# Feed-forward of a hybrid decoder layer: one token tile at a time, or four tiles as 512 moving columns

### Which function is being tuned?

```python
# D_MODEL 1024, SEQ 4096, 16 meta tokens, D_FF 2816, one layer
u = rms_norm(h, norm_mix_g)
proj = u @ w_in + b_in
y_attn = sliding_window_sink_attention(q, k, v, attn_sinks)      # window 128, 8 heads
y_rwkv = rwkv7_time_mix(p_rwkv, ...)                             # delta-rule state update
merged = gates[..., :D_MODEL] * (y_attn @ w_br_attn) + gates[..., D_MODEL:] * (y_rwkv @ w_br_rwkv)
h = h + merged @ w_o
f = rms_norm(h, norm_ffn_g)
h = h + (silu(f @ w_ffn_gate) * (f @ w_ffn_up)) @ w_ffn_down
return rms_norm(h, norm_final_g)[:, N_META:]
```

### What was edited?

The feed-forward now works by groups of four tiles. For each of the 22 hidden chunks, eight matmuls with 512 tokens as moving columns fill a whole PSUM bank for gate, eight another for up, and after all chunks come the down projections of the four tiles, two banks each, over three rotating banks. The elementwise work on a chunk is 128x512, as it was on four chunks of one tile. The four tiles of the first group are normed and transposed on TensorE ahead of the group; the tiles of every later group are normed during the chunks of the group before, and transposed by DMAs on SyncE's queue instead of on TensorE. The residual is read from h1scr a second time for the down projection, and the result is formed in place and stored from there. The mixer's two input weights and the first 1280 columns of the gate and up weights share the memory W1; these columns are fetched in ten DMAs when the mixer's loop comes to i = 31, after the last tile has read its input weights. The rest follows in sixteen DMAs at the start of the second phase. Waits that others imply are dropped, among them most of the lists at the ends of both phases.

```diff
+W1 = es0.enter_context(nc.sbuf_tensor("W1", [128, 20736], BF16))
+wgA = W1[:, 0:10240].rearrange("p (k n) -> p k n", k=8)
+wuA = W1[:, 10240:20480].rearrange("p (k n) -> p k n", k=8)
...
-    wqkv = sb("wqkv", [128, 8, 768], BF16)
-    wfm = sb("wfm", [128, 8, 1824], BF16)
+    wqkv = W1[:, 0:6144].rearrange("p (k n) -> p k n", k=8)
+    wfm = W1[:, 6144:20736].rearrange("p (k n) -> p k n", k=8)
...
     def m_pool(pool):
...
        for i in range(-2, 34):
+            n = i + 1
+            if n == 32:
+                t = pool.dma_start(out=wgA[:, :, 0:256], in_=w_fg.rearrange("(c p) n -> p c n", p=128)[:, :, 0:256])
+                t.then_inc(s_fp_wg0[n % 1], 16)
+                t = pool.dma_start(out=wuA[:, :, 0:256], in_=w_fu.rearrange("(c p) n -> p c n", p=128)[:, :, 0:256])
+                t.then_inc(s_fp_wu0[n % 1], 16)
...
+                t = pool.dma_start(out=wuA[:, :, 1024:1280], in_=w_fu.rearrange("(c p) n -> p c n", p=128)[:, :, 1024:1280])
+                t.then_inc(s_fp_wu4[n % 1], 16)
...
-    wg = sb("wg", [128, 8, DFF], BF16)
-    wu = sb("wu", [128, 8, DFF], BF16)
+    wgB = sb("wgB", [128, 8, 1536], BF16)
+    wuB = sb("wuB", [128, 8, 1536], BF16)
     wd = sb("wd", [128, NFC, D], BF16)
-    FG0, FU0, FG1, FU1, D0, D1 = [ps(i) for i in range(6)]
+    FG = [ps(0), ps(1)]
+    FU = [ps(2), ps(3)]
+    DD = [ps(4), ps(5), ps(6)]
...
+    fT = [sb("fT%d" % k, [128, 8, 512], BF16) for k in range(2)]
+    sil = [sb("sil%d" % k, [128, 512]) for k in range(2)]
+    junk = sil[1][:].bitcast(BF16)
+    aT = sb("aT", [128, NFC, 512], BF16)
...
     def f_pe(pe):
+        pe.wait_ge(s_f_identb, 16)
+        for n in range(1, 5):
+            pe.wait_ge(s_norm_dve, at(NORM_DVE, n, 1, "scale"))
+            if n >= 2:
+                pe.wait_ge(s_fcopy_act, n - 1)
+            for c in range(8):
+                t = pe.transpose(T[:, c * 128:(c + 1) * 128], xsb[:, c * 128:(c + 1) * 128], identb[:])
+            t.then_inc(s_fx_pe, 1)
+        for g in range(8):
+            if g == 0:
+                pe.wait_ge(s_fcopy_act, 4)
+            else:
+                pe.wait_ge(s_fT, 64 * g)
+            for c in range(NFC):
+                if g == 0 and c < 10 and c % 2 == 0:
+                    pe.wait_ge(s_fp_wg[c // 2], 16)
+                if g == 0 and c >= 10 and c % 2 == 0:
+                    pe.wait_ge(s_f_wgB[(c - 10) // 2], 16)
+                if g > 0 or c >= 2:
+                    pe.wait_ge(s_silu_dve, ch(g, c) - 2)
+                for kc in range(8):
+                    t = pe.matmul(FG[c % 2][:], wgate_of(kc, c), fT[g % 2][:, kc, :], start=(kc == 0), stop=(kc == 7))
+                t.then_inc(s_gu_pe, 1)
+                if g == 0 and c < 10 and c % 2 == 0:
+                    pe.wait_ge(s_fp_wu[c // 2], 16)
+                if g == 0 and c >= 10 and c % 2 == 0:
+                    pe.wait_ge(s_f_wuB[(c - 10) // 2], 16)
+                if g > 0 or c >= 2:
+                    pe.wait_ge(s_act_dve, ch(g, c) - 2)
+                for kc in range(8):
+                    t = pe.matmul(FU[c % 2][:], wup_of(kc, c), fT[g % 2][:, kc, :], start=(kc == 0), stop=(kc == 7))
+                t.then_inc(s_gu_pe, 1)
+            for j in range(4):
+                n = 4 * g + j + 1
+                for h in range(2):
+                    k = 2 * (n - 1) + h
+                    if j == 0 and h == 0:
+                        pe.wait_ge(s_act_dve, ch(g, 19))
+                    if k >= 3:
+                        m = (k - 3) // 2 + 1
+                        pe.wait_ge(s_down_dve, at(DOWN_DVE, m, 1, "h1" if (k - 3) % 2 else "h0"))
+                    for fc in range(NFC):
+                        if g == 0 and j == 0 and h == 0 and fc in WD_AT[0:4]:
+                            pe.wait_ge(s_f_wd[WD_AT.index(fc)], 16)
+                        if j == 0 and h == 0 and fc == 20:
+                            pe.wait_ge(s_act_dve, ch(g, 21))
+                        t = pe.matmul(DD[k % 3][:], aT[:, fc, j * 128:(j + 1) * 128], wd[:, fc, h * 512:(h + 1) * 512], start=(fc == 0), stop=(fc == NFC - 1))
+                    t.then_inc(s_dn_pe, 1)
...
     def f_act(act):
+        for n in range(1, 5):
+            act.wait_ge(s_hn[n % 2], dma_at(n, 1))
+            if n >= 2:
+                act.wait_ge(s_fx_pe, n - 1)
+            t = act.activation(out=xsb[:], in_=hn[n % 2][:], func=AF.Square, accum_out=st4[:, 0:1])
+            t.then_inc(s_norm_act, 1)
+            act.wait_ge(s_fx_pe, n)
+            t = act.activation(out=fT[0][:, :, (n - 1) * 128:n * 128], in_=v3(T[:], 128), func=AF.Copy)
+            t.then_inc(s_fcopy_act, 1)
+        for g in range(8):
+            for c in range(NFC):
+                act.wait_ge(s_gu_pe, gu(g, c, 0))
+                if g > 0 or c >= 2:
+                    act.wait_ge(s_act_dve, ch(g, c) - 2)
+                if g > 0 and c == 1:
+                    act.wait_ge(s_down_act, 4 * g)
+                t = act.activation(out=sil[c % 2][:], in_=FG[c % 2][:], func=AF.Tanh, scale=0.5)
+                t.then_inc(s_gu_act, 1)
+                if g < 7 and c in (3, 8, 13, 18):
+                    n = 4 * (g + 1) + (3, 8, 13, 18).index(c) + 1
+                    act.wait_ge(s_hn[n % 2], dma_at(n, 1))
+                    if n >= 6:
+                        act.wait_ge(s_fT, 16 * (n - 5))
+                    t = act.activation(out=xsb[:], in_=hn[n % 2][:], func=AF.Square, accum_out=st4[:, 0:1])
+                    t.then_inc(s_norm_act, 1)
+            for j in range(4):
+                n = 4 * g + j + 1
                 act.wait_ge(s_down_dve, at(DOWN_DVE, n, 1, "h1"))
                 if n >= 2:
+                    act.wait_ge(s_down_act, n - 1)
+                t = act.activation(out=junk, in_=hr[n % 3][:], func=AF.Square, accum_out=st4b[:, 0:1])
                 t.then_inc(s_down_act, 1)
...
     def f_dve(dve):
...
+        for g in range(8):
+            for c in range(NFC):
+                dve.wait_ge(s_gu_act, ch(g, c))
+                t = dve.scalar_tensor_tensor(out=sil[c % 2][:], in0=sil[c % 2][:], scalar=1.0, in1=FG[c % 2][:], op0=ALU.add, op1=ALU.mult)
+                t.then_inc(s_silu_dve, 1)
+                dve.wait_ge(s_gu_pe, gu(g, c, 1))
+                dve.wait_ge(s_silu_dve, ch(g, c))
+                if g > 0 and c == 0:
+                    dve.wait_ge(s_dn_pe, 8 * g)
+                t = dve.scalar_tensor_tensor(out=aT[:, c, :], in0=sil[c % 2][:], scalar=0.5, in1=FU[c % 2][:], op0=ALU.mult, op1=ALU.mult)
+                t.then_inc(s_act_dve, 1)
+                if g < 7 and c in (4, 9, 14, 19):
+                    n = 4 * (g + 1) + (4, 9, 14, 19).index(c) + 1
+                    dve.wait_ge(s_norm_act, n)
+                    t = dve.tensor_scalar(out=st4[:, 1:2], in0=st4[:, 0:1], scalar1=1.0 / D, scalar2=RMS_EPS, op0=ALU.mult, op1=ALU.add)
+                    t.then_inc(s_norm_dve, 1)
+                if g < 7 and c in (5, 10, 15, 20):
+                    n = 4 * (g + 1) + (5, 10, 15, 20).index(c) + 1
+                    dve.wait_ge(s_norm_pool, n)
+                    t = dve.scalar_tensor_tensor(out=xsb[:], in0=hn[n % 2][:], scalar=st4[:, 2:3], in1=grow[:], op0=ALU.mult, op1=ALU.mult)
+                    t.then_inc(s_norm_dve, 1)
+            for j in range(4):
+                n = 4 * g + j + 1
+                dve.wait_ge(s_dn_pe, 2 * n - 1)
+                dve.wait_ge(s_hr[n % 3], dma_at(n, 1, 3))
+                t = dve.tensor_tensor(out=hr[n % 3][:, 0:512], in0=DD[(2 * n - 2) % 3][:], in1=hr[n % 3][:, 0:512], op=ALU.add)
                 t.then_inc(s_down_dve, 1)
+                dve.wait_ge(s_dn_pe, 2 * n)
+                t = dve.tensor_tensor(out=hr[n % 3][:, 512:1024], in0=DD[(2 * n - 1) % 3][:], in1=hr[n % 3][:, 512:1024], op=ALU.add)
+                t.then_inc(s_down_dve, 1)
+                dve.wait_ge(s_down_act, n)
                 t = dve.tensor_scalar(out=st4b[:, 1:2], in0=st4b[:, 0:1], scalar1=1.0 / D, scalar2=RMS_EPS, op0=ALU.mult, op1=ALU.add)
                 t.then_inc(s_down_dve, 1)
+                dve.wait_ge(s_down_pool, n)
+                t = dve.scalar_tensor_tensor(out=hr[n % 3][:], in0=hr[n % 3][:], scalar=st4b[:, 2:3], in1=gfin[:], op0=ALU.mult, op1=ALU.mult)
                 t.then_inc(s_down_dve, 1)
...
     def f_pool(pool):
...
+        for k in range(6):
+            t = pool.dma_start(out=wgB[:, :, k * 256:(k + 1) * 256], in_=w_fg.rearrange("(c p) n -> p c n", p=128)[:, :, 1280 + k * 256:1536 + k * 256])
+            t.then_inc(s_f_wgB[k], 16)
+            t = pool.dma_start(out=wuB[:, :, k * 256:(k + 1) * 256], in_=w_fu.rearrange("(c p) n -> p c n", p=128)[:, :, 1280 + k * 256:1536 + k * 256])
+            t.then_inc(s_f_wuB[k], 16)
+        for k in range(4):
+            t = pool.dma_start(out=wd[:, WD_AT[k]:WD_AT[k + 1], :], in_=w_fd.rearrange("(c p) n -> p c n", p=128)[:, WD_AT[k]:WD_AT[k + 1], :])
+            t.then_inc(s_f_wd[k], 16)
...
     def f_sp(sp):
```

(198 more changed lines are left out.)

830 lines of the change are left out of this document (124 added, 706 removed).

### Where does the old version spend its time?

How to read it: one execution, slowest core, us unless ns; L and a number is a source line. 1 busy time by engine, 2 the same in 40 slices (tenths; PEclk the granted TensorE clock), 3 DMA queues, 4 the chain that set the end, 5 groups by cost and what they waited for, 6 DMA issues and landing times.

```text
span 2929.8 us, 103401 instructions; the slowest of 8 cores (2913.5 to 2929.8 us)
## 1 busy us (share of the span) xinstructions
PE 2649.1 (90%) x43370; PEld 2171.3 (74%) x43370; DVE 1632.2 (56%) x3646; ACT 1228.5 (42%) x2892; POOL 772.2 (26%) x1195
## 2 busy tenths in 40 slices
PE   3689999999999999999999998447999999999998
PEld 2567777777777777778777777346787888888886
DVE  1667777677677676776777765112343433433343
ACT  1346555565565565655656554101222222222221
POOL 3224434344344343443443433200000000000000
PEclk8689999999999999999999998758999999999999
DMA  9500100100101001001010010592010101010100
GB/s 164 94 10 24 46 24 24 46 24 32 39 24 46 24 24 46 24 32 39 24 46 25 24 38 17 106 159 62 30 45 30 45 31 45 31 45 31 45 31 23
DMA packets 56748, 125.80 MB, mean 43 GB/s; under 512 B 8160, under 2 KB 29792, under 8 KB 56288
## 3 DMA queue, kind: packets, MB, share of 16 engines
q1 hardware_dynamic: 29216, 87.69, 8.7%
q0 software_dynamic: 27072, 31.49, 7.6%
HBM read 117.10 MB, written 33.55 MB: 51 GB/s over the span
## 4 chain that ended last, share of the span: by engine, by line
PE 79%; ACT 6%; issue 5%; DVE 4%; DMA 3%; another core or an unknown queue 1%; POOL 1%; DVEq 0%; ACTq 0%; POOLq 0%; SPq 0%
PE f_ps L2265 5%; PE f_ps L2269 5%; PE m_ps L839 3%; PE m_ps L741 2%; PE m_ps L773 2%; PE m_ps L636 2%; PE f_ps L2319 2%; PE f_ps L2335 2%; PE f_ps L2327 2%; PE f_ps L2343 2%; PE f_ps L2351 2%; PE m_ps L346 2%; PE m_ps L299 2%; PE m_ps L444 2%; PE f_ps L2254 2%
## 5 line engine op out<-in xcount | busy, mean ns | idle before, releaser
L2265 PE MATMUL f_ps<-f_wd,f_aT 128*128 128x512 bf16 x704 | 159.8, 383 | 29.5 <-DMA f_wd<-w_fd 28.6
L2409 ACT ACTIVATE f_ob<-f_h 128x1024 f32<-128x1024 f32 x32 | 33.8, 1057 | 344.1 <-DVE f_h L2491 344.1
L2617 POOL TENSOR_TENSOR f_st<-f_st,f_rm 128x1 f32<-128x1 f32 x32 | 17.7, 554 | 538.2 <-DVE f_st L2470 538.2
L2269 PE MATMUL f_ps<-f_wd,f_aT 128*128 128x512 bf16 x704 | 157.2, 379 | 0.0
L2265 PEld LDWEIGHTS f_ps<-f_wd,f_aT 128*128 128x128 bf16 x704 | 68.1, 99 | 107.4 <-issue 33.4
L2623 POOL TENSOR_TENSOR f_st4b<-f_st4b,f_rm 128x1 f32<-128x1 f32 x32 | 17.6, 549 | 466.1 <-DVE f_st4b L2504 466.1
L2269 PEld LDWEIGHTS f_ps<-f_wd,f_aT 128*128 128x128 bf16 x704 | 68.9, 98 | 83.1
L2488 DVE TENSOR_TENSOR f_h<-f_ps,f_h 128x512 f32<-128x512 f32 x32 | 22.1, 692 | 131.5 <-PE f_ps L2265 131.5
L1987 POOL TENSOR_TENSOR m_Yf<-m_Yf,m_Wb 128x512 f32<-128x512 f32 x32 | 40.6, 1267 | 205.4 <-DVE m_Yf L1657 205.4
L2491 DVE TENSOR_TENSOR f_h<-f_ps,f_h 128x512 f32<-128x512 f32 x32 | 22.1, 692 | 129.8 <-PE f_ps L2269 129.8
L1902 POOL TENSOR_TENSOR m_ss<-m_ss,m_rm 128x8 f32<-128x8 f32 x33 | 54.2, 1644 | 140.7 <-DVE m_ss L1363 140.7
(11 more groups left out here) (492 smaller groups left out, 8449.0 us busy)
## 6 DMA issues: line engine op xcount, KB each, us to landing
m_xb<-xe SPq DMA_DIRECT2D x33, 512.0 KB, 5.6
m_xr<-xe SPq DMA_DIRECT2D x32, 512.0 KB, 4.4
h1scr<-m_xr SPq DMA_DIRECT2D x32, 512.0 KB, 2.8
f_h<-h1scr SPq DMA_DIRECT2D x32, 512.0 KB, 4.5
out<-f_ob SPq DMA_DIRECT2D x32, 512.0 KB, 2.9
f_wd<-w_fd POOLq DMA_DIRECT2D x2, 2816.0 KB, 101.0
f_wg<-w_fg POOLq DMA_DIRECT2D x5, 1024.0 KB, 43.1
f_wu<-w_fu POOLq DMA_DIRECT2D x5, 1024.0 KB, 47.7
```

Source lines behind the costliest of these rows:

```text
L2265: t = pe.matmul(D0[:], aT[n % 2][:, fc, :], wd[:, fc, 0:512], start=(fc == 0), stop=(fc == NFC - 1))
L2269: t = pe.matmul(D1[:], aT[n % 2][:, fc, :], wd[:, fc, 512:1024], start=(fc == 0), stop=(fc == NFC - 1))
```

### How fast was the old version?

| what | value |
|---|---|
| time, median of 2 runs | 2942.09 us (2940.05 to 2944.12) |
| profiled execution, its own time | 2931.13 us |
| its span (core 7, the slowest; the cores 2913.5 to 2929.8) | 2929.8 us |
| PE busy | 2649.1 us (90%) |
| DVE / ACT / POOL busy | 1632.2 / 1228.5 / 772.2 us |
| granted TensorE clock, 1870 to 1890 us | 0.50 |
| granted TensorE clock, 2000 to 2850 us | 1.00 |
| DMA moved, 1900 to 1950 us | 158 GB/s |
| DMA moved, 2300 to 2850 us | 38 GB/s |

### What was expected?

TensorE bounds the feed-forward: group start 1907, plus 5 for low clock, plus 912 for eight groups, ends the last matmul at 2824 instead of 2921 us. With 97 us less and the tail unchanged: 2845 us, range 2815 to 2900.

### Faster or slower?

Faster: a run takes 2.7% less time than it did.

The change takes 2855.62 us (median; before, timed beside it, 2937.22 us). The ratio to before is 0.9729, with a 95% interval from 0.9715 to 0.9743: 2.7% faster. The predicted time was 2845 us, with a range of 2815 to 2900 us.

A forecast was written before the change was run, and what follows sets the result against it.

The forecast's parts named there:

- the start of the feed-forward: Before the first down projection, begun only at 1992.4 us: waits for weights, the last 28.6 us, called the larger part of the saving.
- The steady rate: TensorE in the feed-forward's steady part: a tile goes from 29.6 to 28.5 us, saving 35 us; eight groups take 912 us.
- The weights land before they are needed: Feed-forward start: 35 us of work in hand; the other 12.1 MB land in 76 us, around 1950, before needed.
- the sum: End of the last matmul: 1907 + 5 + 912 = 2824 us, against 2921 before.
- The head: Before the first group: four tiles normed first, about 6 us each, so the group begins near 1907 us.
- the smaller risks: The ten fetches delaying GpSimd's mixer work, unsized, and stalls at group boundaries, 2 to 5 us each.
- No stall on the DMA transposes: ScalarE has some 13 us of room per transpose; the strongest risk: at 35 us each, about 21 waits cost 460 us.
- the point where the gain is gone: DMA transposes in the feed-forward: at 18 us each the time would be 2940 us.
- The low clock: Start of the first group: perhaps 5 us lost at the lower clock.
- the 97 us: End of the last matmul at 2824 instead of 2921 us, 97 us less, with the tail the same.
- The stalls of 2 to 5 us at group boundaries: Between groups of the feed-forward: a smaller risk of stalls, 2 to 5 us each.

### Why was the prediction right?

The time came out 10.6 us above the predicted 2845 us, inside the range, and faster as forecast. The main cause is as predicted in kind: the start of the feed-forward, where TensorE stood waiting for 17.3 MB of weights. Between its first gate matmul and its last matmul it lost 81.5 us against its steady rate before, 59.8 of them in waits for weights, and 18.8 us after, none of them in such waits. What made this gain is mostly the grouping: each piece of weights is used for four tiles when it lands, so the down weights are wanted 76 us after the first gate matmul (44 blocks of 1.727 us) and not after about 22 (twelve blocks of 1.787 us and eight transposes). With grouping and no early fetch the loss was 40 us (the kernel took 2857 to 2863 us); with the early fetch and no grouping the time fell only from 2937 to about 2920 us (ratio 0.9941), as TensorE still waited 27.8 us for the down weights.

Point by point:

- **The steady rate: right.** It was forecast that a tile goes from 29.6 to 28.5 us, 35 us in all. A group took 113.96 us, 28.5 a tile. Two parts make it: 32 matmuls of 128 columns take 1.787 us where 8 of 512 take 1.727, and the eight TensorE transposes of a tile, 0.45 us, are gone. With the gate and up matmuls split back into 128 columns, all else kept, a group took 116.60 us and the kernel 2876 us. The Trainium skill, in "TensorE: Matmul & The Clock Gate", section "Wait — 56ns, not 53.3ns?", puts a fixed cost of about 2.5 ns on each matmul at the full clock, with 55.6 and 215.7 ns start to start for 128 and 512 columns. This trace agrees: 1.787 / 32 = 55.8 ns and 1.727 / 8 = 215.9 ns.
- **The weights land before they are needed: right, with far less room than forecast.** After the change no wait for weights is left. But the fetch was to end around 1950 us, and it ended at 1985.7. It began at 1877.4, and its 12.1 MB took 108 us instead of 76, which is 112 GB/s. The 160 GB/s of the sum was what all queues had moved together; from 1877 to 1987 us they moved 177 GB/s, but 7.3 of these 19.5 MB were loads and transposes of SyncE. The first down projection began at 2009 us, after 16 us of losses that were not forecast; in the run where these were gone, the last weights landed at 1995.2 us and it began at 1996.9. The prediction also credited the 1280 columns fetched early. They take 21 us off TensorE's loss and cost the mixer's tail 7 to 10 us, so that their net worth is some 4 to 10 us of the 80 (an estimate from two executions without them); the larger part is the grouping.
- **The head, the norms and transposes of the first four tiles, with gate work from about 1907 us: right in length, 7 us late.** It took 42.1 us from the last mixer matmul. What was late is the mixer, 1872.5 instead of 1865.5 us. GpSimd issues the ten early fetches, 9 us, ahead of its rope work (the rotary position step on queries and keys) for the last tile, and TensorE waits 8.7 us for that result. Before there is no such wait, and with all weights fetched in the second phase the mixer ended at 1858 to 1860 us (medians of the cores) instead of 1870. The wait after the change:

```profile
PE m_T L343 <- POOL m_qkb L1815: 8.7, 1, 8.7
```

  The prediction named this among the smaller risks and put nothing in the sum for it.
- **No stall on the DMA transposes: the step that missed.** The prediction saw about 13 us of room for each transpose, took 18 us in every group as the point where the gain is gone, and put nothing in the sum for a wait. In the steady groups a transpose lands in 3.0 us and TensorE never waits. In the first group it shares the DMA engines with the weight fetch, and takes 10.8 us in the median and up to 20.0. There ScalarE waited 23.1 us in two waits before it could overwrite the normed tile, and TensorE stood for 12.5 us. With two buffers in turn these waits vanished and the ratio went from 0.9729 to 0.9681, 14 us (give or take some 8, an estimate from the two intervals); in the traces the stretch from the first gate matmul to the first down projection fell from 94.6 to 78.1 us.
- **The low clock, 5 us: near in size, by luck.** 18.8 us lost, less 12.5 us of waits, leave 6.3. Only 2 of these lie at the start of the first group, where all 5 were forecast (the first sixteen matmuls took 5.5 us instead of 3.45); some 4 stand behind the two waits that were not foreseen. Without those waits the eight groups took 913.8 us, 2.1 over their steady 911.7.

The sum of the misses, 7 us of mixer, 0.6 of head, 12.5 of waits and 1.3 of clock, is 21.4 us; the steady rate gave back 0.3. The last matmul was forecast to end at 2824 us and ended at 2845.1 us. That the time is only 10.6 us off is partly luck: the 97 us were taken from a median of 2942.09 us, 11 us above the profiled execution of before (2931.13 us), while the median after is less than 2 us above its profiled one (2853.84 us). The stalls of 2 to 5 us at group boundaries, another of the smaller risks, did not come: a group of 528 matmuls took 113.96 us, 215.8 ns each.

### What carries over to other kernels?

When a phase begins with a weight fetch that nothing can hide, count how much work each landed byte feeds before the next kind of weight is wanted: four tiles per weight instead of one turned 22 us of work in hand into 76 us, and was worth more than fetching 30% of the weights early. Fetches moved ahead of a phase are issued by some engine, and their issue time stands in front of that engine's other work there; look for what waits on it. When a fetch is timed by the rate that all queues reached together, take off what the other queues will move in that time. A buffer shared between an elementwise operation and a DMA should be judged by the DMA's latency under the heaviest traffic, not by a quiet one.

### What was not expected of the hardware?

- GpSimd issued 16 DMAs (identb and 15 of 512 KB) at about 0.9 us each, and the next ones mostly 2 to 6 us apart, while the first ones drained. With 26 fetches ahead of a norm, a 0.6 us operation of GpSimd with its operand ready at 1871.7 us ran at 1914.0 us, and the kernel took 2879 us instead of 2857 to 2863.
- A DMA transpose of a 128x1024 bf16 tile landed in 3.0 us on a quiet queue and in up to 20.0 us beside the weight fetch, while all queues together moved 140 to 220 GB/s; plain loads of 512 KB went from about 5 us to 10.7 us (median) in the same stretch.
- After a wait of 7.5 us in the first group the granted clock read 0.50, the 1.2 GHz level, and the next eight matmuls of 512 columns took 3.57 us instead of 1.89 (at 1962.28 us in the timeline after). The two short waits so cost 16 us where they lasted 12.5.
